# One stage for attention, projections and convolution in a hybrid encoder layer

**Profile.** The page is one execution under the profiler, slowest core; times in us unless marked ns, Lnnn a source line. Parts: engine busy times, 40 slices in busy tenths (PEclk is TensorE's granted clock), DMA queues, the critical chain, the costliest instruction groups (busy, mean ns, idle before and its releaser), DMA issues.

```text
span 1306.7 us, 24165 instructions; the slowest of 8 cores (1297.8 to 1306.7 us)
## 1 busy us (share of the span) xinstructions
PE 1086.0 (83%) x7770; PEld 543.0 (42%) x7770; DVE 521.6 (40%) x857; ACT 606.6 (46%) x1296; POOL 380.3 (29%) x470
## 2 busy tenths in 40 slices
PE   3776599499999799887853338989999999999998
PEld 1443344244444344436751114434444444444443
DVE  2566412602020202325876644516163351624416
ACT  3455699498989532128964435630202112021120
POOL 5446625700000100003554420041514325142240
PEclk9888599698989799998985559979999999999999
DMA  9831206000000000004000017342232122332006
GB/s 120 122 60 34 41 4 97 1 2 2 2 2 2 1 1 1 1 1 67 3 2 1 1 40 165 118 65 33 33 58 39 33 34 33 45 51 35 2 1 258
DMA packets 51303, 52.48 MB, mean 40 GB/s; under 512 B 28272, under 2 KB 38768, under 8 KB 51184
## 3 DMA queue, kind: packets, MB, share of 16 engines
q0 software_dynamic: 20800, 27.76, 14.7%
q1 hardware_dynamic: 30384, 23.19, 6.4%
HBM read 64.01 MB, written 8.39 MB: 55 GB/s over the span
## 4 chain that ended last, share of the span: by engine, by line
PE 65%; ACT 9%; DVE 9%; issue 7%; POOL 5%; DMA 3%; DVEq 0%; ACTq 0%; POOLq 0%; SPq 0%
PE p_psU L1219 17%; PE p_psD L1231 17%; PE p_ps_o L547 8%; PE p_ps_l L537 8%; PE p_psX L731 4%; PE p_psC L722 3%; ACT s_PT L589 2%; PE p_psZ L698 2%; POOL s_yg L1074 2%; DVE s_x L1160 1%; DVE s_attn L625 1%; ACT s_scr L1143 1%; ACT s_scr L979 1%; DMA s_xb<-x 1%; DMA s_xt<-x 1%
## 5 line engine op out<-in xcount | busy, mean ns | idle before, releaser
L1249 DVE TENSOR_TENSOR s_x<-s_x,p_psD 128x512 f32<-128x512 f32 x256 | 175.6, 687 | 270.7 <-PE p_psD L1231 270.3
L589 ACT ACTIVATE s_PT<-p_ps_l 128x512 bf16<-128x512 f32 x512 | 254.0, 895 | 28.5 <-PE p_ps_l L537 26.1
L1240 ACT ACTIVATE s_rl<-p_psU 128x512 bf16<-128x512 f32 x128 | 76.4, 597 | 344.7 <-PE p_psU L1219 340.6
L1219 PE MATMUL p_psU<-s_hT,s_wup 128*128 128x512 bf16 x1024 | 225.2, 382 | 1.6 <-DVE s_hT L1155 1.6
L1231 PE MATMUL p_psD<-s_wdn,s_actT 128*128 128x512 bf16 x1024 | 222.3, 379 | 0.0
L537 PE MATMUL p_ps_l<-s_QT,s_KT 96*128 96x512 bf16 x512 | 198.0, 390 | 2.5 <-DMA s_QT<-s_Qtm 2.5
L1206 POOL TENSOR_TENSOR s_actT<-s_rl 128x512 bf16<-128x512 bf16 x128 | 133.0, 1039 | 122.6 <-ACT s_rl L1240 118.5
L547 PEld LDWEIGHTS p_ps_o<-s_Vt,s_PT 128*128 128x128 bf16 x2048 | 101.9, 98 | 133.3 <-issue 129.7
L1219 PEld LDWEIGHTS p_psU<-s_hT,s_wup 128*128 128x128 bf16 x1024 | 100.6, 98 | 124.8 <-issue 5.7
L547 PE MATMUL p_ps_o<-s_Vt,s_PT 128*128 128x65 bf16 x2048 | 148.1, 195 | 4.3 <-ACT s_PT L589 1.5
L1231 PEld LDWEIGHTS p_psD<-s_wdn,s_actT 128*128 128x128 bf16 x1024 | 100.4, 98 | 120.7
(11 more groups left out here) (217 smaller groups left out, 1462.1 us busy)
## 6 DMA issues: line engine op xcount, KB each, us to landing
s_xt<-x SPq DMA_DIRECT2D x16, 512.0 KB, 3.9
s_wup<-w_up POOLq DMA_DIRECT2D x8, 1024.0 KB, 11.0
s_wdn<-w_dn POOLq DMA_DIRECT2D x8, 1024.0 KB, 10.0
out<-s_x SPq DMA_DIRECT2D x16, 512.0 KB, 2.8
s_xb<-x POOLq DMA_DIRECT2D x16, 256.0 KB, 8.2
s_wB<-w_in POOLq DMA_DIRECT2D x8, 256.0 KB, 12.5
s_wo<-w_out POOLq DMA_DIRECT2D x8, 256.0 KB, 10.0
s_wB<-w_in POOLq DMA_DIRECT2D x8, 128.0 KB, 5.8
```

Of the source, the lines that this page charges most:

```text
L589: A.activation(PT[i % NPT][:], ps_l[i % NPL][:], AF.Exp, scale=96 ** -0.5).then_inc(a_E, 1)
L1219: ins = T.matmul(psU[iu % 4][:], lhsT=wup[sl][:, dc, tk(fc)], rhs=hT[:, dc, tb * 512:(tb + 1) * 512], start=dc == 0, stop=dc == 7)
L1240: A.activation(rl[iu % 2][:], psU[iu % 4][:], AF.Relu).then_inc(a_rl, 1)
L1249: V.tensor_tensor(x1[:, t, cs], x1[:, t, cs], psD[n % 4][:], ALU.add).then_inc(v_acc, 1)
```

**Starting point.**

| what | value |
|---|---|
| time, median of 3 runs | 1308.72 us (1308.69 to 1309.62) |
| time of the profiled execution | 1307.72 us |
| span on the core shown | 1306.7 us |
| TensorE busy | 1086.0 us, 83% |
| ScalarE busy | 606.6 us, 46% |
| VectorE busy | 521.6 us, 40% |
| GpSimd busy | 380.3 us, 29% |
| chain that ended last | TensorE 65%, ScalarE 9%, VectorE 9% |

**Task.**

```python
h = rms_norm(x)
c_q, c_kv, k_pe, z, xbc, dt_raw = split(h @ w_in)          # 256, 128, 32, 512, 1024, 16
q = rope(rms_norm(rms_norm(c_q) @ w_uq))                   # 8 heads of 96
k, v = ...                                                 # 8 heads of 96 and of 64
attn = rms_norm(softmax(q @ k.T * 96**-0.5) @ v)           # dense, 512 wide
xs, B, C = split(silu(depthwise_conv5(xbc) + conv_b))      # 512, 256, 256
y = ssd_scan(xs, dt_f, B, C) + reversed_ssd_scan(xs, dt_b, B, C) + d_skip * xs
ssm = rms_norm(y * silu(z))
x = x + concat(attn, ssm) @ w_out
x = x + square(relu(rms_norm(x) @ w_up)) @ w_down          # 4096 wide
```

**Change tried.** Stages 2 and 3 become one stage of 256 steps. A step takes two heads, 512 queries and 128 keys: two logits matmuls, one exponential over 1024 columns, and two matmuls with V stationary beside 64 columns of ones, so that the output comes out with its features on the partitions and the queries as columns, the denominators in the rows of ones. The z, x, B and C projections and the convolution are cut into units and issued as fillers, two matmuls a step. SiLU is half of its argument times one plus a tanh, in one ScalarE and two VectorE passes. The denominators go by DMA to a column tile, through a reciprocal, to DRAM and back as a broadcast. The norm of the output is a matmul against ones, a power on GpSimd, and a second trip through DRAM. xs and B are transposed by DMA and not on TensorE. The output stays in QT, z in hT, and the scan's partial output gets a buffer of its own. The scan's constants and its dt are computed after the new stage.

```diff
@@ stage 1
-                            A.mul(Vt[:, t, :, 0:64], psV[:].rearrange("p (h d) -> p h d", d=64), rxs[:, t, 2:3]).then_inc(a_V, 1)
+                            A.mul(Vt[:, t, :, 0:3:2, :], psV[:].rearrange("p (h e d) -> p h e d", e=2, d=64), rxs[:, t, 2:3]).then_inc(a_V, 1)
-                    G.memset(Vt[:, :, :, 64:65], 1.0).then_inc(g_ones, 1)
+                    G.memset(Vt[:, :, :, 1, :], 1.0).then_inc(g_ones, 1)
@@ TensorE: attention, and the fillers
-                            T.matmul(ps_l[step % NPL][:], lhsT=KT[:, h, tk(kt)], rhs=QT[0:96, h, qsl(qc)], start=True, stop=True).then_inc(p_L, 1)
...
-                            for qt in range(4):
-
-                                ins = T.matmul(ps_o[hh % 2][:, qt, 0:65], lhsT=PT[i % NPT][:, tk(qt)], rhs=Vt[:, kt, h, :],
...
+            base = []
+            for i in range(8):
+                for j in range(4):
+                    base.append(("x", i, j))
+                    if i > 0:
+                        base.append(("c", i - 1, j))
...
+            SIZE = {"x": 8, "c": 5, "z": 8, "n": 4}
...
+                q = 0 if step < 8 else 2 if step < N_IT + 2 else 5
+                if N_IT > step >= 16 and step % 16 == 2:
+                    q += 2
+                if N_IT > step >= 16 and step % 16 == 3:
+                    q -= 2
...
+                for step in range(STEPS):
+                    if step < N_IT:
+                        P, kt = divmod(step, 16)
+                        qc, hp = divmod(P, 4)
+                        if step >= 2:
+                            T.wait_ge(a_E, step - 1)
+                        for e in range(2):
+                            ins = T.matmul(psL[step % 2][:, e * 512:(e + 1) * 512], lhsT=KT[:, 2 * hp + e, tk(kt)], rhs=QT[0:96, 2 * hp + e, qsl(qc)],
+                                           start=True, stop=True)
+                        ins.then_inc(p_L, 1)
+                    for i in (step - 3, step - 2):
+                        if not 0 <= i < N_IT or (i % 16 == 0) != (i == step - 3):
+                            continue
...
+                        T.wait_ge(a_E, i + 1)
+                        if kt == 0 and P > 0:
+                            T.wait_ge(v_ev, P)
+                        for e in range(2):
+                            ins = T.matmul(psO[e][:], lhsT=Vt[:, kt, hp, e:e + 2, :].rearrange("p a d -> p (a d)"), rhs=PT[i % NPT][:, e * 512:(e + 1) * 512],
+                                           start=kt == 0, stop=kt == 15)
+                        ins.then_inc(p_PV, 1)
+                    for _ in range(quota[step]):
+                        next(filler)
@@ ScalarE
-                            A.activation(PT[i % NPT][:], ps_l[i % NPL][:], AF.Exp, scale=96 ** -0.5).then_inc(a_E, 1)
+                        A.activation(PT[step % NPT][:], psL[step % 2][:], AF.Exp, scale=96 ** -0.5).then_inc(a_E, 1)
+                    for n in ends.get(step - 2, []):
+                        if units[n][0] in "cz":
+                            k = sidx[units[n]]
+                            A.wait_ge(v_F, n + 1)
+                            if k > 0:
+                                A.wait_ge(v_silu, k)
+                            A.activation(tt[:], xb2[k % 2][:], AF.Tanh).then_inc(a_th, 1)
@@ VectorE: units at step - 1, SiLU's product at step - 3, the head pairs
+                    P = pair_at(step, 17)
+                    if P is not None:
+                        V.wait_ge(p_PV, 16 * (P + 1))
+                        if P > 0:
+                            V.wait_ge(v_mul, P)
+                        V.tensor_copy(oA[:], psO[0][:])
+                        V.tensor_copy(oB[:], psO[1][:]).then_inc(v_ev, 1)
+                    P = pair_at(step, 21)
+                    if P is not None:
+                        V.wait_ge(d_rt, 32 * (P + 1))
...
+                        V.reciprocal(rr[:], rt[:]).then_inc(v_rr, 1)
+                    P = pair_at(step, 26)
+                    if P is not None:
+                        qc, hp = divmod(P, 4)
+                        V.wait_ge(d_rb, 32 * (P + 1))
+                        V.tensor_tensor(QT[0:64, 2 * hp, qsl(qc)], oA[0:64, :], rb[0:64, :], ALU.mult)
+                        V.tensor_tensor(QT[64:128, 2 * hp, qsl(qc)], oB[64:128, :], rb[64:128, :], ALU.mult).then_inc(v_mul, 1)
@@ SyncE's queue
+                Y.dma_start(out=rxbc[:], in_=rx_d.unsqueeze(0).to_broadcast([128, S])).then_inc(d_rxb, 16)
...
+                        if kind == "c" and CC[a] < 4:
+                            Y.wait_ge(v_silu, sidx[units[n]] + 1)
+                            Y.dma_start_transpose(out=xs_tm[:, 4 * b:4 * b + 4, tk(CC[a])], in_=BCT[:, CC[a], b * 512:(b + 1) * 512]).then_inc(d_xst[CC[a]], 16)
...
+                        Y.dma_start(out=rt[:, 0:4], in_=oA[64:65, :]).then_inc(d_rt, 16)
+                        Y.dma_start(out=rt[:, 4:8], in_=oB[0:1, :]).then_inc(d_rt, 16)
...
+                            Y.dma_start(out=scr_d[P, e].rearrange("(p k) -> p k", k=4), in_=rr[:, 4 * e:4 * e + 4]).then_inc(d_sc, 16)
...
+                            Y.dma_start(out=rb[64 * e:64 * e + 64, :], in_=scr_d[P, e].unsqueeze(0).to_broadcast([64, 512])).then_inc(d_rb, 16)
@@ the scan's set-up
+        def stage3_ready(E):
+            E.wait_ge(v_nm, 4)
+            E.wait_ge(v_silu, 48)
+
+        def pool3():
+            stage3_ready(G)
...
+            def act4():
+                stage3_ready(A)
+                a_then(A.activation(a_bc[:], pbc[:, B_ALOG:B_ALOG + 16], AF.Exp))
...
+                A.wait_ge(g_dtx, 4)
+                a_then(A.activation(dtx[:], dtx[:], AF.Exp))
```

More of the change, by code:

```diff
@@ new lines, in build_nc, with z_tile, B_tile, mixA @@
+        phS = ExitStack()
+        sbS = lambda name, shape, dt=F32: phS.enter_context(nc.sbuf_tensor("s_" + name, shape, dt))
+        BCT = sbS("BCT", [128, 4, S], BF16)
+        xs_tm = sbS("xs_tm", [128, NT, 512], BF16)
+        g_ssd, v_set, a_abc, a_dt = sem("g_ssd"), sem("v_set"), sem("a_abc"), sem("a_dt")
+        SSDC = 12
+        def z_tile(t):
+            return hT[:, 0:4, tk(t)]
+        def B_tile(c, g):
+            return QT[:, 2 * (2 * g + c // 8) + 1, tk(c % 8)]
+        def mixA(j, t):
+            return QT[:, 2 * j, tk(t)]
@@ new lines, in stage3_ready @@
+        def stage3_ready(E):
[3 more added lines that the diff above has]
+            stage3_ready(G)
+            g_then(G.memset(Tm[:], 1.0))
+            G.affine_select(out=Tm[:, 0, :], in_=Tm[:, 0, :], pattern=[[1, 128]], compare_op=ALU.is_ge,
+                            fill=0.0, base=0, channel_multiplier=-1).then_inc(g_ssd, 1)
+            G.affine_select(out=Tm[:, 1, :], in_=Tm[:, 1, :], pattern=[[-1, 128]], compare_op=ALU.is_ge,
+                            fill=0.0, base=0, channel_multiplier=1).then_inc(g_ssd, 1)
+            g_then(G.memset(nmask[:], 0.0))
+            G.affine_select(out=nmask[:, 0, :], in_=nmask[:, 0, :], pattern=[[1, 128]], compare_op=ALU.is_ge,
+                            fill=NEG, base=0, channel_multiplier=-1).then_inc(g_ssd, 1)
+            G.affine_select(out=nmask[:, 1, :], in_=nmask[:, 1, :], pattern=[[-1, 128]], compare_op=ALU.is_ge,
+                            fill=NEG, base=0, channel_multiplier=1).then_inc(g_ssd, 1)
+            for h in range(8):
+                G.tensor_scalar(dskipI[:, h, :], ident_b[:], pbc[:, B_DSKIP + h:B_DSKIP + h + 1], None, ALU.mult).then_inc(g_ssd, 1)
@@ new lines, in data_ready, with yo_state, dve_state, pe4 @@
+        def data_ready(E):
+            for i in range(4):
+                E.wait_ge(d_xst[i], 64)
+            E.wait_ge(d_Bt, 128)
+        pool3()
+        with ExitStack() as ph5:
+            sb5 = lambda name, shape, dt=F32: ph5.enter_context(nc.sbuf_tensor("s_" + name, shape, dt))
+            ps5 = lambda name, shape, dt=F32: ph5.enter_context(nc.psum_tensor("p_" + name, shape, dt))
+            da = sb5("da", [128, 2, NT, 8])
+            acs = sb5("acs", [128, 2, NT, 8])
+            negu = sb5("negu", [128, 2, NT, 8])
+            eacs = sb5("eacs", [128, 2, NT, 8])
+            wsb = sb5("wsb", [128, 2, NT, 8])
+            cdec = sb5("cdec", [128, 2, NT, 8])
+            tmp5 = sb5("tmp5", [128, 256])
+            ypart = sb5("ypart", [128, NT, 512])
+            state = [sb5(f"state{d_}", [128, 512]) for d_ in range(2)]
+            prevbf = [sb5(f"prevbf{d_}", [128, 512], BF16) for d_ in range(2)]
+            Et = [sb5(f"Et{i}", [128, 8, 128], BF16) for i in range(2)]
+            Mt = [sb5(f"Mt{i}", [128, 8, 128], BF16) for i in range(2)]
+            xsw = [sb5(f"xsw{i}", [128, 512], BF16) for i in range(2)]
+            t1s = [sb5(f"t1_{i}", [128, 512]) for i in range(2)]
+            yg = sb5("yg", [128, 512])
+            ynb = sb5("ynb", [128, 512], BF16)
+            scr5 = sb5("scr5", [128, 512], BF16)
+            ss5 = sb5("ss5", [128, NT, 4])
+            da_hi = sb5("da_hi", [128, 2, NT, 8], BF16)
+            da_lo = sb5("da_lo", [128, 2, NT, 8], BF16)
```

(228 more changed lines are left out.)

890 lines of the change are left out of this document (339 added, 551 removed).

**Outcome.** Run time went up by 3.2%.

The change takes 1351.97 us (median of 4 runs), against 1308.7 us before: a ratio of 1.0319, with a 95% interval from 1.0282 to 1.0355. It is slower by 3.2%.

A forecast was written before the change was run, and what follows sets the result against it. TensorE's matmuls were taken to bound the new stage at 336 us; adding 13 (start), 16 (turnovers) and 18 (end) gave 383 us in place of 444, so about 1248 us, stated as 1250, range 1228 to 1284.

The forecast's parts named there:

- the pace: New stage: TensorE bounds it with 1568 matmuls of 512 columns at 0.215 us each, 336 us.
- ScalarE fits below TensorE: Each step of the new stage: two 512-column exponentials take 0.99 us and tanh 0.13 us, under about 1.29 us of matmuls.
- sixteen head-pair turnovers: Within the new stage: 1 us each, 16 us, as denominators take three dependent DMAs and VectorE waits in order.
- the start: Start of the new stage: 13 us for slow clock, first weights and broadcast row not yet there.
- the end: End of the new stage and scan set-up: 18 us, doubled from 9, as constants, softplus and table loads no longer hide.
- The named rival: New stage: each step's waits hold the clock at 0.68, 336 us become 494, kernel about 1405 us; slower overall given 0.06.

**Why the prediction was wrong.**

**The forecast and the outcome.** It said 1250 us (1228 to 1284), from a new stage of 383 us. The kernel took 1352 us and the stage about 484 us. The main cause is the norm of the attention output: for each of four query blocks its inverse root goes to DRAM in 512 pieces of 4 bytes and comes back as a broadcast, 9.2 and 15.0 us to landing, while VectorE, which works in order, waits for it and TensorE, which needs VectorE, stops. With that trip alone taken away the kernel took 0.9814 of the time before (0.979 to 0.9839), where the change takes 1.0319: 66 us, more than the whole loss of 43 us.

**Held: the pace.** The forecast gave 0.215 us for each of 1568 matmuls. The first undisturbed stretch has 521 in 111 us, 0.213 us each, at a granted clock of 0.99.

**Held: ScalarE fits below TensorE.** The forecast had exponentials and tanh together take less time than the matmuls of a step. In that stretch ScalarE is busy for 88.73 of 111 us. One 1024-column exponential takes 1.02 us, close to the 0.99 us that was worked out, and all 256 exponentials and 48 tanh passes of the stage follow on one table load, so the two alternate without reloading. The Trainium skill, "ScalarE: Activation LUTs", section "Table sets: the hidden batching unit", puts exp and tanh in one table set; the trace agrees with its one load.

**Failed: the norm's trip has no term in the sum.** To the matmuls the forecast added 16 us for sixteen head-pair turnovers, for the denominators' trip of three dependent DMAs that VectorE waits for in order. In the first undisturbed stretch, where five head pairs end, the matmuls go on at 0.213 us each, so no such loss shows there. The norm's second trip through DRAM, which is in the diff, four times, and which VectorE also waits for in order, was put at nothing. It costs three stalls of 19, 19 and 18 us and a longer end. In the account by stretches, the running stretches and the start take 379 us where the forecast had 365 with the turnovers in; the stalls add 56 us; the end takes 49 us where it had 18. That is 14, 56 and 31 us, the 101 us by which the stage missed. Of the 49 us, 27.1 us are the last block's norm, from its matmul to its use, and 15 us the scan's set-up behind it, which by itself would have fitted into the 18 us.

**Why the trip was so long.** The grain of its write. With the row written in 16-byte pieces, and its two DMAs and its place in VectorE's order kept, the write landed in 3.0 us, the read in 6.7 us, and the kernel took 0.9883 of the time before. The Trainium skill, "DMA: Bandwidth & Descriptors", section "Rules for kernel authors", says that a non-contiguous last dimension becomes one descriptor per element; the trace agrees: while the last row of 2 KB, 512 elements, was written, 528 packets were counted, all under 512 bytes.

**Why moving the wait did not do.** With the row of the first three blocks used 22 steps later, and from a tile of its own, the kernel still took 1333 us. At the first block the denominators' DMAs behind the row took 9 and 15 us, and VectorE stood 19.2 us for them. And 4-byte writes that nobody reads, added where the trip had been taken away, cost some 19 us on cores 0 to 3. So both halves count: the pieces slow the DMAs around them, and here VectorE, which works in order, turned that into a stop of TensorE too. What in the queue or the memory makes other transfers slow beside such a write is not shown by these runs.

**Failed by less: the start.** The forecast allowed 13 us for the slow clock, the first weights and the broadcast row of token scales. The first filler waited 10.6 us for weights that landed 20 us after issue, and the stretch to 176 us has 40 matmuls in 26 us. That row, too, is written in pieces of 4 bytes, right behind the last transposes of Q: on four of the eight cores the first logits matmul came only at 159 to 162 us, on the others at 147 to 150 us. With the row made on chip it came at 148 to 154 us on all eight, and 9 us were given back (1343 us), or 10 us where the norm's trip was gone too.

**The named rival.** As the strongest way to end slower the forecast named the clock: if the waits of each step held it at 0.68, the kernel would take 1405 us. It was not held there: it was 0.99 in the first undisturbed stretch. In the first stall it was 0.79 in the 8 us in which TensorE stopped, then 0.50 until 312 us, though TensorE ran again from 309.2 us. Its fall is a price of the stalls, not their cause.

**What stays open.** Without either row's trip the kernel took about 1275 us, 25 us above the forecast. By the same account its stage of 412 us, on the core shown, is a start of 26 us, 360 us of running and 26 us from the last filler to the scan, where the forecast had 13, 352 and 18. VectorE still waits for the denominators there, 37.9 us in 15 waits, TensorE waits 9.4 us for the diagonal tiles from which VectorE prepares the row of token scales, and the norm's logarithm and exponential cost seven table loads of 1.28 us in four blocks; what each of these costs the kernel was not taken apart.

**What to carry to other kernels.**

List every trip through memory in a diff and price each by a row of its own shape: here a 2 KB row in 4-byte pieces took 24 us to DRAM and back as a broadcast, and the same row in 16-byte pieces 10 us. From the norm's matmul to its use it was 27.1 us with the 4-byte row, and 6.1 us with matmuls against ones, a logarithm and an exponential in its place. Then look which engine waits for it in order and what else that engine feeds: here each wait of VectorE for the row, 17.7 us and more, stopped TensorE. When such a wait is moved away, look at what stands beside the transfer in its queue.

**What the runs showed of the hardware that was not expected.**

With the token scales made on chip, one of VectorE's small multiplications was held while GpSimd worked beside it. The columns are those of an order of time:

```profile
152.62 1.53 DVE L695 TENSOR_SCALAR s_xb<-s_ident_f,s_rxs 128x128 f32<-128x128 f32 x4
156.28 12.21 DVE L695 TENSOR_SCALAR s_xb<-s_ident_f,s_rxs 128x128 f32<-128x128 f32 x4
160.35 7.47 POOL L775 TENSOR_TENSOR s_wR<-s_wR,s_pcol 128x1024 bf16<-128x1024 bf16 x4
```

The same group of four instructions took 1.53 us and, with GpSimd at its bfloat16 products from 156.05 to 167.8 us, 12.21 us. One of the four took 11.66 us; the median of the sixteen is 0.28 us. TensorE waited 9.8 us for them. With both rows made on chip it came again, 11.89 us for the group. It is not so on every core: in the run shown, the longest of the sixteen took 11.4 to 12.1 us on cores 1, 2 and 6 and less than 2 us on the others. That GpSimd's work is the cause is inferred from the times; no run takes it away.
